# Expert stage of a decoder layer: gate and up products with the tokens as stationary operand, each as three fp32r products

## The chip, the core and the metric

The kernel runs on one core of a Trainium2 chip. The metric is the time of one execution on the device in microseconds; the number shown is the median of three runs. An execution profiled by the hardware gives the trace from which all rows come. Its engines are TensorE (PE, its weight loads PEld), VectorE (DVE), ScalarE (ACT), GpSimd (POOL) and SyncE (SP, which only issues transfers here).

## The reference, cut to what matters

One layer over 512 tokens of width 1024: a modulated input, a joint projection, four kinds of attention with 4 heads of 64 each, gated mixing, an output product, a layer norm, and then a mixture of 16 experts (width 512) of which each token takes two. The change lies in the last part:

```
hid  = silu(h @ w_gate[e]) * (h @ w_up[e])
term = combine[..., e:e + 1] * (hid @ w_down[e])
out  = term if out is None else out + term
```

h is the normed x times (1 + scale2) plus shift2. Only tokens routed to expert e have a weight in `combine` that is not zero, so the kernel computes for each expert its own tokens alone. All is float32. Each expert has three weight matrices of 2 MB (gate and up 1024x512, down 512x1024).

## The kernel before, in words

Each engine has its own program, and semaphores order them. The parts up to the expert stage stay as they are: attention (one mixer of four heads in each turn of a loop, two heads a step) with the joint projection and the mixing gates, the output product, layer norm and router.

Products in the projection are *split products* (L530 to L537): an operand in float32 is written as a high part in fp32r (a rounded copy, by ScalarE, L816) and a low part (the difference, by GpSimd, L1347), and the product is the sum of high x high, high x low and low x high (L534, L535, L536), each one fp32r matmul of 512 moving columns. Products of the expert stage and the output product are plain float32 matmuls. A float32 matmul shows in the trace as two instructions, an fp32r one as one.

After the router the chosen rows of x are scattered by GpSimd into a table in memory with 128 slots for each expert (`x_slots`, L1414). If no expert has more than 128 tokens, each engine takes the second branch of its `If`; the trace shows this branch. There, experts go through two sets of buffers (`slot`), turn by turn.

TensorE for expert e (`sel_expert`, L758): gate and up with the weights as stationary 128x128 tiles and the 128 tokens as moving columns (L768; 4 column tiles x 8 k-chunks x 2 matrices = 64 float32 matmuls, two instructions each), so the hidden tile comes out transposed, as the down product wants it. Then `sel_turn` (L751) transposes the next expert's x (8 transposes, L755). Then down (L779; 8 float32 matmuls of 512 columns) with the hidden tile as stationary operand. ScalarE takes Silu (L907), stores y and loads x two experts ahead (L902, L922). VectorE scales and shifts the transposed x out of PSUM (L1273), multiplies hidden (L1280) and takes y out of PSUM times gate2 (L1288). GpSimd rests, but for scaling `tokens` by alpha at the start (L1431).

SP loads gate and up of expert e+2 when both products of expert e are done (`gu_used`, L455), and down of e+2 when down of e is done (`dn_used`, L459). At the end, rows of y are gathered back: the low slots first, after the store of y(14) (L1435; scaled by ScalarE, L914, and added by GpSimd, L1441), then the high slots, after the store of y(15), and the last layer norm follows on all engines.

## Time and profile before

| | |
|---|---|
| median of 3 runs | 1066.55 us (1066.28 to 1067.62) |
| profiled execution | 1066.84 us, span 1065.0 us |
| TensorE busy | 949.0 us, 89% |
| VectorE, ScalarE, GpSimd busy | 458.1, 258.8, 327.9 us |
| mean granted clock of TensorE | 0.938 |
| DMA | 221.46 MB, 208 GB/s over the span |

The span is the time from the first to the last instruction of the profiled execution; what lies around it makes the rest of its time. Busy time of TensorE counts overlapping matmuls once, and their single durations are longer than the distance of their starts. The expert stage runs from the first gate matmul at 670.29 us to the last y product at 1029.90 us.

### The profile page before, as it was taken

Reading aid. Unit: us, or ns where it says so; the run is one execution under the profiler, and the core shown is the slowest. Engines: PE = TensorE matmul, PEld = TensorE weight load, DVE = VectorE, ACT = ScalarE, POOL = GpSimd, SP = SyncE. Lnnn points to the kernel's source line nnn. Section 1 sums busy time; section 2 is a strip of 40 time slices with the busy share of each in tenths; the row PEclk is TensorE's granted clock in tenths of the full one; section 3 lists DMA queues with packets and bytes.
Section 4 is the critical chain, followed back from the end, with each engine's and each line's share of the span. In section 5 each row is a group of like instructions: output and inputs, shape, how many; then the busy total and the mean of one; then the engine's idle time right before and its main releaser. Section 6 shows DMA issues by size and latency. Waiting matters only on the chain.

```text
span 1065.0 us, 13654 instructions
## 1 busy us (share of the span) xinstructions
PE 949.0 (89%) x5231; PEld 735.3 (69%) x5231; DVE 458.1 (43%) x919; ACT 258.8 (24%) x452; POOL 327.9 (31%) x192
## 2 busy tenths in 40 slices
PE   1699999999999999999999982899999999999960
PEld 1474877787777777787775541778887788877840
DVE  4725935576565846404554473221112211132217
ACT  0234244613552354325450210000000000000011
POOL 0240535384546644563632113300000000000066
PEclk9895999899999999899999995899999999999985
DMA  9930445335552565155544628399988999889543
GB/s 351 279 112 1 129 159 194 133 107 174 187 181 60 167 199 185 47 165 174 179 158 164 237 77 322 101 345 331 349 312 309 333 337 343 332 295 338 195 141 115
DMA packets 131883, 221.46 MB, mean 208 GB/s; under 512 B 8608, under 2 KB 70388, under 8 KB 131592
## 3 DMA queue, kind: packets, MB, share of 16 engines
q1 hardware_dynamic: 124792, 195.83, 53.7%
q10 hardware_dynamic: 4752, 16.78, 3.9%
q0 software_dynamic: 2304, 8.39, 2.2%
q8 instruction: 22, 0.36, 0.1%
q14 instruction: 13, 0.11, 0.0%
HBM read 206.01 MB, written 23.15 MB: 215 GB/s over the span
## 4 chain that ended last, share of the span: by engine, by line
PE 78%; DVE 6%; issue 5%; DMA 3%; ACT 3%; POOL 3%; SPq 0%; POOLq 0%; DVEq 0%; ACTq 0%
PE bank L768 11%; PE tr_both L768 11%; PE bank L779 11%; PE bank L534 9%; PE bank L536 8%; PE bank L535 8%; PE bank L671 5%; PE bank L554 2%; DMA arena<-in_w_ada 2%; PE bank L645 2%; PE bank L646 2%; PE bank L647 2%; PE bank L755 1%; PE bank L619 1%; PE tr_both L606 1%
## 5 line engine op out<-in xcount | busy, mean ns | idle before, releaser
L1347 POOL TENSOR_TENSOR wlo<-arena,whi 128x1024 fp32r<-128x1024 f32 x68 | 168.6, 2483 | 236.8 <-ACT whi L816 236.8
L534 PE MATMUL bank<-h_hi,whi 128*128 128x512 f32 x480 | 195.1, 406 | 7.6 <-DVE h_lo L978 3.3
L536 PE MATMUL bank<-h_hi,wlo 128*128 128x512 f32 x480 | 188.6, 393 | 0.0
L535 PE MATMUL bank<-h_lo,whi 128*128 128x512 f32 x480 | 188.2, 392 | 0.0
L768 PEld LDWEIGHTS bank<-mask_t,arena 128*128 128x128 f32 x1024 | 117.5, 195 | 4.3 <-issue 4.3
L768 PEld LDWEIGHTS tr_both<-mask_t,arena 128*128 128x128 f32 x1024 | 115.6, 192 | 3.8 <-issue 3.8
L768 PE MATMUL bank<-mask_t,arena 128*128 128x128 f32 x1024 | 117.7, 278 | 0.6 <-DVE mask_t L1273 0.6
L768 PE MATMUL tr_both<-mask_t,arena 128*128 128x128 f32 x1024 | 115.6, 275 | 0.0
L779 PE MATMUL bank<-arena,mask_t 128*128 128x512 f32 x256 | 114.1, 598 | 1.6 <-DVE mask_t L1280 0.9
L534 PEld LDWEIGHTS bank<-h_hi,whi 128*128 128x128 f32 x480 | 90.8, 189 | 34.0 <-issue 9.8
L1435 POOL DMA_INDIRECT mixedT<-y_slots,slot_i x4 | 3.9, 970 | 338.1 <-DMA y_slots<-soft 337.1
L536 PEld LDWEIGHTS bank<-h_hi,wlo 128*128 128x128 f32 x480 | 90.8, 189 | 20.0
L535 PEld LDWEIGHTS bank<-h_lo,whi 128*128 128x128 f32 x480 | 91.2, 190 | 17.3
L779 PEld LDWEIGHTS bank<-arena,mask_t 128*128 128x128 f32 x256 | 47.3, 190 | 58.8 <-issue 57.1
L816 ACT ACTIVATE whi<-arena 128x1024 fp32r<-128x1024 f32 x68 | 70.9, 1051 | 0.0
L1061 DVE CUSTOM_DVE_ANT_0 soft<-bank,arena 128x128 f32<-128x128 f32 (+3 forms) x64 | 28.7, 487 | 93.6 <-issue 93.6
L869 ACT ACTIVATE soft<-soft,npeak 128x128 f32<-128x128 f32 (+3 forms) x64 | 35.5, 556 | 96.4 <-PE tr_both L606 62.7
L671 PE MATMUL bank<-arena,mixedT 128*128 128x512 f32 x128 | 56.5, 594 | 2.2 <-issue 2.2
L1280 DVE TENSOR_TENSOR mask_t<-bank,mask_t 128x512 f32<-128x512 f32 x8 | 5.5, 692 | 110.2 <-PE bank L768 110.2
L1390 POOL TENSOR_TENSOR mixedT<-mixedT,soft 128x512 f32<-128x512 f32 x32 | 41.3, 1291 | 37.5 <-DVE soft L1092 35.9
L1280 DVE TENSOR_TENSOR mask_t<-tr_both,mask_t 128x512 f32<-128x512 f32 x8 | 5.5, 692 | 109.4 <-PE tr_both L768 109.4
L852 ACT ACTIVATE bc<-bank 128x512 f32<-128x512 f32 x32 | 18.7, 597 | 134.5 <-PE bank L536 134.5
(175 smaller groups left out, 1148.4 us busy)
## 6 DMA issues: line engine op xcount, KB each, us to landing
arena<-in_w_exp_gate SPq DMA_DIRECT2D x16, 2048.0 KB, 9.1
arena<-in_w_exp_up SPq DMA_DIRECT2D x16, 2048.0 KB, 15.7
arena<-in_w_exp_down SPq DMA_DIRECT2D x16, 2048.0 KB, 14.6
arena<-in_w_ada SPq DMA_DIRECT2D x32, 512.0 KB, 3.7
arena<-in_w_merge_gate SPq DMA_DIRECT2D x32, 512.0 KB, 3.9
arena<-in_w_in SPq DMA_DIRECT2D x28, 512.0 KB, 3.9
arena<-row_bias SPq DMA_DIRECT2D x16, 640.0 KB, 5.1
arena<-in_w_ada SPq DMA_DIRECT2D x8, 1024.0 KB, 12.9
```

The source lines that it names most:

```text
L534: pe.matmul(ps[:], whi[:, slot, k, :], h_hi[:, k, :], start=(k == 0), stop=False)
L535: pe.matmul(ps[:], whi[:, slot, k, :], h_lo[:, k, :], start=False, stop=False)
L536: mm = pe.matmul(ps[:], wlo[:, slot, k, :], h_hi[:, k, :], start=False, stop=(k == KC - 1))
L554: pe.matmul(sc_ps[n % 2][:, 0:P * i + P], qiT[lo:lo + DH, h // 2, i * P:i * P + P], kiT[lo:lo + DH, 0:P * i + P], start=True, stop=True).t ...
L671: mm = pe.matmul(ps[:], mixedT[:, k, t * P:t * P + P], w_o[:, half, k, :], start=(k == 0), stop=(k == KC - 1))
L768: mm = pe.matmul(ps[:, f * P:f * P + P], w[:, k, f * P:f * P + P], hselT[:, k, :], start=(k == 0), stop=(k == KC - 1))
L779: mm = pe.matmul(banks[6 + half][:], sel_hid[:, f, :], w_ed[slot][:, f, 512 * half:512 * half + 512], start=(f == 0), stop=(f == FC - 1))
L816: act.activation(whi[:, j % RING], raw[:, j % RING], ACT.Copy).then_inc(hi_r, 1)
L869: act.activation(prob[:, b, 0:w], logit[:, b, 0:w], ACT.Exp, bias=npeak[:, b:b + 1], accum_out=rsum[:, b:b + 1]).then_inc(exp_r, 1)
L1061: dve.tensor_tensor_reduce(logit[:, b, 0:w], sc_ps[b][:, 0:w], bias_t[:, b, OFF[i]:OFF[i + 1]], SCALE, TAKEN, ALU.add, ALU.max, peak[:, b: ...
L1347: pool.tensor_tensor(wlo[:, slot], raw[:, slot], whi[:, slot].bitcast(F32), ALU.subtract).then_inc(lo_r, 1)
L1390: pool.tensor_tensor(mixedT[:, c, :], mixedT[:, c, :], gated[:, c % 2, :], ALU.add).then_inc(mixed_r, 1)
```

## The change

Gate and up now have the tokens stationary and the weights moving, 512 columns at once, and are split products. Their result is tokens by hidden, so the hidden tile has to be transposed for down. In detail:

- ScalarE writes the high part of each weight matrix in four pieces of 128x1024 (`w_high`) into `w_hi_g` and `w_hi_u`, which lie where `hT` and `mixedT` were, one buffer each. VectorE writes the low part (`w_low`) over the raw weights. TensorE waits for each piece (`w_lo_r`).
- ScalarE, no longer VectorE, scales and shifts the transposed x (`h_sel`) and writes its high part; VectorE its low part (`h_low`).
- TensorE: `sel_product` (8 k-chunks x 3 matmuls), `turn_hid` (4 transposes) and `sel_down_product`. The order for expert e is the first half of gate(e), `turn_hid(e-1)`, the second half, transposes of x(e+1), down(e-1), up(e).
- Gate and up loads have a semaphore each and are issued apart, in the order gate(e+2), down(e+1), up(e+2).
- The low rows of y are gathered into the first expert buffer (`y_low`).

The diff, cut to its core; blocks of removed lines stand in the listing above:

```
+        w_lo = [nc.alloc_sbuf_tensor_at(f"w_lo{i}", [P, 8, 1024], F32R, offset=arena_at + at * 1024)
+                for i, at in enumerate((48, 0))]
...
+        w_hi_g = nc.alloc_sbuf_tensor_at("w_hi_g", [P, 4, 1024], F32R, offset=hT_at)
...
+        w_hi_u = nc.alloc_sbuf_tensor_at("w_hi_u", [P, 4, 1024], F32R, offset=mixed_at)
...
-        hselT = room[:, 0:1024].rearrange("p (k n) -> p k n", k=KC)
-        sel_silu = room[:, 1024:1536]
-        sel_hid = room[:, 1536:2048].rearrange("p (c n) -> p c n", c=FC)
+        hs_hi = [nc.alloc_sbuf_tensor_at(f"hs_hi{i}", [P, KC, P], F32R, offset=mask_at + 4096 * i) for i in range(2)]
+        hs_lo = [nc.alloc_sbuf_tensor_at("hs_lo0", [P, KC, P], F32R, offset=mask_at + 8192),
+                 nc.alloc_sbuf_tensor_at("hs_lo1", [P, KC, P], F32R, offset=bc_at)]
+        sel_silu = room[:, 3072:3584]
+        hselT = bcf[:, 2048:3072].rearrange("p (k n) -> p k n", k=KC)
+        sel_hid = bcf[:, 3072:3584]
+        sel_hidT = bcf[:, 3584:4096].rearrange("p (c n) -> p c n", c=FC)
...
-        y_low = acc
+        y_low = part(48, 16).rearrange("p (t n) -> p t n", t=ST)
...
+            def gate_load(slot, e):
+                src = a["w_exp_gate"][0, bass.ds(e, 1)].rearrange("o (k p) n -> p (o k) n", p=P)
+                sp.dma_start(w_eg[slot], src).then_inc(g_in[slot], 16)
             def up_load(slot, e):
-                for dst, name in ((w_eg, "w_exp_gate"), (w_eu, "w_exp_up")):
-                    src = a[name][0, bass.ds(e, 1)].rearrange("o (k p) n -> p (o k) n", p=P)
-                    sp.dma_start(dst[slot], src).then_inc(gu_in[slot], 16)
+                src = a["w_exp_up"][0, bass.ds(e, 1)].rearrange("o (k p) n -> p (o k) n", p=P)
+                sp.dma_start(w_eu[slot], src).then_inc(u_in[slot], 16)
             def down_load(slot, e):
                 src = a["w_exp_down"][0, bass.ds(e, 1)].rearrange("o (k p) n -> p (o k) n", p=P)
                 sp.dma_start(w_ed[slot], src).then_inc(dn_in[slot], 16)
+            def gate_next(slot, e):
+                sp.wait_ge(g_used, e - 1)
+                gate_load(slot, e)
+            def up_next(slot, e):
+                sp.wait_ge(u_used, e - 1)
+                up_load(slot, e)
+            def down_next(slot, e):
+                sp.wait_ge(dn_used, e - 1)
+                down_load(slot, e)
             sp.wait_ge(logits_r, STEPS * MIXERS)
             sp.wait_ge(rows_full, 4)
+            gate_load(0, 0)
             up_load(0, 0)
             down_load(0, 0)
             sp.wait_ge(pj_full, PJ_END + 8)
+            gate_load(1, 1)
             up_load(1, 1)
             down_load(1, 1)
-            with sp.Fori(1, E // 2) as g:
...
+            gate_next(0, 2)
+            up_next(0, 2)
+            with sp.Fori(1, E // 2 - 1) as g:
+                gate_next(1, 2 * g + 1)
+                down_next(0, 2 * g)
+                up_next(1, 2 * g + 1)
+                gate_next(0, 2 * g + 2)
+                down_next(1, 2 * g + 1)
+                up_next(0, 2 * g + 2)
+            gate_next(1, E - 1)
+            down_next(0, E - 2)
+            up_next(1, E - 1)
+            down_next(1, E - 1)
...
-            def sel_turn(slot, turn):
-                pe.wait_ge(sel_in[slot], 16 * turn + 16)
+            def sel_turn(slot, e):
+                pe.wait_ge(sel_in[slot], 8 * (e - slot) + 16)
                 for k in range(KC):
                     mm = pe.transpose(banks[k // 4][:, (k % 4) * P:(k % 4) * P + P], x_sel[:, slot, k * P:k * P + P], eye[:])
                 mm.then_inc(selt_full, 1)
-            def sel_expert(slot, turn, first=False, last=False):
...
+            def sel_product(ps, slot, e, which, us):
+                w_hi = (w_hi_g, w_hi_u)[which]
+                for u in us:
+                    pe.wait_ge(w_lo_r, 8 * e + 4 * which + u + 1)
+                    for k in (2 * u, 2 * u + 1):
+                        cut = slice(512 * (k % 2), 512 * (k % 2) + 512)
+                        pe.matmul(ps[:], hs_hi[slot][:, k, :], w_hi[:, u, cut], start=(k == 0), stop=False)
+                        pe.matmul(ps[:], hs_lo[slot][:, k, :], w_hi[:, u, cut], start=False, stop=False)
+                        mm = pe.matmul(ps[:], hs_hi[slot][:, k, :], w_lo[slot][:, 4 * which + u, cut],
+                                       start=False, stop=(k == KC - 1))
+                return mm
+            def sel_gate(slot, e, us):
+                if 0 in us:
+                    pe.wait_ge(hs_lo_r, e + 1)
+                    pe.wait_ge(sel_silu_r, e)
+                return sel_product(banks[2], slot, e, 0, us)
+            def sel_up_product(slot, e):
+                pe.wait_ge(sel_hid_r, e)
+                sel_product(banks[3], slot, e, 1, range(4)).then_inc(u_used, 1)
+            def turn_hid(e):
                 pe.wait_ge(sel_hid_r, e + 1)
-                pe.wait_ge(dn_in[slot], 16 * turn + 16)
-                if not first:
-                    pe.wait_ge(y_sel_r, 2 * e)
+                for f in range(FC):
+                    mm = pe.transpose(banks[4][:, f * P:f * P + P], sel_hid[:, f * P:f * P + P], eye[:])
+                mm.then_inc(hidt_full, 1)
+            def sel_down_product(slot, e):
+                pe.wait_ge(hidt_r, e + 1)
+                pe.wait_ge(dn_in[slot], 8 * (e - slot) + 16)
+                pe.wait_ge(y_sel_r, 2 * e)
                 for half in range(2):
                     for f in range(FC):
-                        mm = pe.matmul(banks[6 + half][:], sel_hid[:, f, :], w_ed[slot][:, f, 512 * half:512 * half + 512],
+                        mm = pe.matmul(banks[6 + half][:], sel_hidT[:, f, :], w_ed[slot][:, f, 512 * half:512 * half + 512],
                                        start=(f == 0), stop=(f == FC - 1))
                     mm.then_inc(sel_down if half == 0 else dn_used, 1)
+            def sel_expert(slot, e, last=False):
+                sel_gate(slot, e, (0, 1))
+                turn_hid(e - 1)
+                sel_gate(slot, e, (2, 3)).then_inc(g_used, 1)
+                if not last:
+                    sel_turn(1 - slot, e + 1)
+                sel_down_product(1 - slot, e - 1)
+                sel_up_product(slot, e)
             pe.wait_ge(most_r, 1)
             most_pe = pe.value_load(most_i[0:1, 0:1], min_val=0, max_val=S)
@@ -791,13 +859,16 @@
                         expert(slot, 2 * g + slot, g)
             with pe.Else():
                 sel_turn(0, 0)
-                sel_expert(0, 0, first=True)
...
+                pe.wait_ge(hs_lo_r, 1)
+                sel_product(banks[2], 0, 0, 0, range(4)).then_inc(g_used, 1)
+                sel_turn(1, 1)
+                sel_product(banks[3], 0, 0, 1, range(4)).then_inc(u_used, 1)
+                with pe.Fori(0, E // 2 - 1) as g:
+                    sel_expert(1, 2 * g + 1)
+                    sel_expert(0, 2 * g + 2)
+                sel_expert(1, E - 1, last=True)
+                turn_hid(E - 1)
+                sel_down_product(1, E - 1)
...
-            def sel_expert(slot, turn, last=False, e_last=False):
...
+            def w_high(slot, e, which):
+                act.wait_ge((g_in, u_in)[which][slot], 8 * (e - slot) + 16)
+                src = (w_eg, w_eu)[which][slot]
+                for u in range(4):
+                    act.activation((w_hi_g, w_hi_u)[which][:, u, :], src[:, 2 * u:2 * u + 2, :].rearrange("p k n -> p (k n)"),
+                                   ACT.Copy).then_inc(w_hi_r, 1)
+            def h_sel(slot, e):
+                act.wait_ge(selt_full, e + 1)
+                for k in range(KC):
+                    act.activation(hselT[:, k, :], banks[k // 4][:, (k % 4) * P:(k % 4) * P + P], ACT.Identity,
+                                   bias=ada_c[:, 3, k:k + 1], scale=ada_c[:, 4, k:k + 1]).then_inc(hsel_r, 1)
+                act.wait_ge(hsel_r, KC * e + KC)
+                act.activation(hs_hi[slot][:], hselT, ACT.Copy).then_inc(hs_hi_r, 1)
+            def silu_of(e):
+                act.wait_ge(g_used, e + 1)
+                act.activation(sel_silu, banks[2][:], ACT.Silu).then_inc(sel_silu_r, 1)
+            def y_store(slot, e):
                 act.wait_ge(y_sel_r, 2 * e + 2)
                 act.dma_start(y_rows[:, bass.ds(e, 1), :].rearrange("p o n -> p (o n)"), y_sel[:, slot]).then_inc(y_out[slot], 16)
+            def sel_expert(slot, e, load=True):
+                act.wait_ge(u_used, e)
+                w_high(slot, e, 1)
+                silu_of(e)
+                h_sel(1 - slot, e + 1)
+                if load:
+                    sel_load(1 - slot, e + 3)
+                w_high(1 - slot, e + 1, 0)
+                y_store(1 - slot, e - 1)
...
+                w_high(0, 0, 0)
                 act.wait_ge(scattered, 16 * 2 * ST)
                 sel_load(0, 0)
                 sel_load(1, 1)
-                with act.Fori(0, E // 2 - 1) as g:
...
+                w_high(0, 0, 1)
+                h_sel(0, 0)
+                sel_load(0, 2)
+                silu_of(0)
+                h_sel(1, 1)
+                sel_load(1, 3)
+                w_high(1, 1, 0)
+                with act.Fori(0, E // 2 - 2) as g:
+                    sel_expert(1, 2 * g + 1)
+                    sel_expert(0, 2 * g + 2)
+                sel_expert(1, E - 3, load=False)
+                sel_expert(0, E - 2, load=False)
+                act.wait_ge(u_used, E - 1)
+                w_high(1, E - 1, 1)
+                silu_of(E - 1)
+                y_store(0, E - 2)
+                for t in range(ST):
+                    act.wait_ge(y_low_in[t], 16)
+                    act.activation(y_low[:, t, :], y_low[:, t, :], ACT.Copy, scale=wt[:, 0, t:t + 1]).then_inc(y_scaled, 1)
+                for h in range(2):
+                    act.wait_ge(y_sel_r, 2 * (E - 1) + 1 + h)
+                    cut = slice(512 * h, 512 * h + 512)
+                    act.dma_start(y_rows[:, E - 1, cut], y_sel[:, 1, cut]).then_inc(y_out[1], 16)
...
-            def sel_hsel(e_done):
...
+            def w_low(slot, e, which, us):
+                src = (w_eg, w_eu)[which][slot]
+                for u in us:
+                    dve.wait_ge(w_hi_r, 8 * e + 4 * which + u + 1)
+                    dve.tensor_tensor(w_lo[slot][:, 4 * which + u, :], src[:, 2 * u:2 * u + 2, :].rearrange("p k n -> p (k n)"),
+                                      (w_hi_g, w_hi_u)[which][:, u, :].bitcast(F32), ALU.subtract).then_inc(w_lo_r, 1)
+            def h_low(slot, e):
+                dve.wait_ge(hs_hi_r, e + 1)
+                dve.tensor_tensor(hs_lo[slot][:], hselT, hs_hi[slot][:].bitcast(F32), ALU.subtract).then_inc(hs_lo_r, 1)
+            def hid_of(e):
                 dve.wait_ge(sel_silu_r, e + 1)
-                dve.wait_ge(gu_used, e + 1)
-                dve.tensor_tensor(sel_hid.rearrange("p c n -> p (c n)"), banks[3 + 2 * slot][:], sel_silu, ALU.mult)\
-                   .then_inc(sel_hid_r, 1)
+                dve.wait_ge(u_used, e + 1)
+                dve.tensor_tensor(sel_hid, banks[3][:], sel_silu, ALU.mult).then_inc(sel_hid_r, 1)
+            def hid_t(e):
+                dve.wait_ge(hidt_full, e + 1)
+                dve.tensor_copy(sel_hidT.rearrange("p c n -> p (c n)"), banks[4][:]).then_inc(hidt_r, 1)
+            def y_of(slot, e, half):
+                dve.wait_ge((sel_down, dn_used)[half], e + 1)
+                dve.tensor_tensor(y_sel[:, slot, 512 * half:512 * half + 512], banks[6 + half][:],
+                                  bc[:, 1, 512 * half:512 * half + 512], ALU.mult).then_inc(y_sel_r, 1)
+            def sel_expert(slot, e, kept=True, last=False):
+                w_low(slot, e, 1, (0, 1))
+                hid_t(e - 1)
+                w_low(slot, e, 1, (2, 3))
+                if kept:
+                    dve.wait_ge(y_out[1 - slot], 8 * (e - 3 - (1 - slot)) + 16)
                 if not last:
-                    sel_hsel(e + 2)
...
+                    h_low(1 - slot, e + 1)
+                y_of(1 - slot, e - 1, 0)
+                if not last:
+                    w_low(1 - slot, e + 1, 0, (0, 1))
+                y_of(1 - slot, e - 1, 1)
+                if not last:
+                    w_low(1 - slot, e + 1, 0, (2, 3))
+                hid_of(e)
...
+                w_low(0, 0, 0, range(4))
+                w_low(0, 0, 1, range(4))
+                h_low(0, 0)
+                h_low(1, 1)
+                w_low(1, 1, 0, range(4))
+                hid_of(0)
+                sel_expert(1, 1, kept=False)
+                sel_expert(0, 2, kept=False)
                 with dve.Fori(1, E // 2 - 1) as g:
-                    for slot in range(2):
-                        sel_expert(slot, g)
-                sel_expert(0, E // 2 - 1)
-                sel_expert(1, E // 2 - 1, last=True)
+                    sel_expert(1, 2 * g + 1)
+                    sel_expert(0, 2 * g + 2)
+                sel_expert(1, E - 1, last=True)
+                hid_t(E - 1)
+                dve.wait_ge(y_out[1], 8 * (E - 4) + 16)
+                for half in range(2):
+                    y_of(1, E - 1, half)
```

## Rows read from the trace of the kernel before

**Rows 1.** The page: busy share by engine, and the chain that ended last by engine.

```profile
PE 949.0 (89%) x5231; PEld 735.3 (69%) x5231; DVE 458.1 (43%) x919; ACT 258.8 (24%) x452; POOL 327.9 (31%) x192
...
PE 78%; DVE 6%; issue 5%; DMA 3%; ACT 3%; POOL 3%; SPq 0%; POOLq 0%; DVEq 0%; ACTq 0%
```

**Rows 2.** Windows, columns as headed: one period, and the stretch of the start.

```profile
core 0: us, PE busy (x) PEld busy (x) DVE busy (x) ACT busy (x) POOL busy (x), PEclk, DMA share, GB/s
753.88:776.24 22.36, 22.30 (x155) 18.24 (x154) 4.72 (x12) 1.88 (x2) 0.00 (x0) 1.00 0.89 329
...
660.00:680.00 20.00, 11.68 (x77) 11.31 (x78) 2.64 (x8) 1.60 (x2) 11.02 (x4) 0.64 0.26 96
```

**Rows 3.** Timeline (start, duration, engine, line, names, count): one period, TensorE.

```profile
753.54 1.04 PE L755 MATMUL bank<-eye,soft 128*128 128x128 f32 x8
...
754.64 7.13 PE L779 MATMUL bank<-arena,mask_t 128*128 128x512 f32 x16
...
761.60 14.45 PE L768 MATMUL bank<-mask_t,arena 128*128 128x128 f32 x128
...
775.89 1.04 PE L755 MATMUL bank<-eye,soft 128*128 128x128 f32 x8
```

**Rows 4.** Timeline, TensorE, projection: first and last of 41 starts.

```profile
129.62 0.39 PE L535 MATMUL bank<-h_lo,whi 128*128 128x512 f32 x1
...
138.69 0.40 PE L536 MATMUL bank<-h_hi,wlo 128*128 128x512 f32 x1
```

**Rows 5.** Groups by form, ScalarE, VectorE, GpSimd: busy us, mean ns | idle before.

```profile
L816 ACT ACTIVATE whi<-arena 128x1024 fp32r<-128x1024 f32 x68 | 70.9, 1051 | 0.0
...
L907 ACT ACT_TABLE_LOAD x7 | 9.0, 1283 | 116.9 <-DVE soft L1288 96.8 <-issue 20.0
...
L852 ACT ACT_TABLE_LOAD x3 | 3.8, 1283 | 0.1
...
L1288 DVE TENSOR_TENSOR soft<-bank,bc 128x512 f32<-128x512 f32 x32 | 22.1, 692 | 64.1 <-PE bank L779 64.1
...
L1133 DVE SCALAR_TENSOR_TENSOR tokens<-tokens,rstd,bc 128x1024 f32<-128x1024 f32 x4 | 5.1, 1285 | 3.1 <-POOL rstd L1403 3.1
...
L1347 POOL TENSOR_TENSOR wlo<-arena,whi 128x1024 fp32r<-128x1024 f32 x68 | 168.6, 2483 | 236.8 <-ACT whi L816 236.8
```

**Rows 6.** Timeline, ScalarE: the eight scaled copies of one token tile.

```profile
624.22 2.90 ACT L894 ACTIVATE hT<-tr_both,ada_c 128x128 f32<-128x128 f32 x8 [7.22 <-PE tr_both L681]
```

**Rows 7.** One line, VectorE (ns min/median/max); GpSimd's timeline beside it.

```profile
L978 DVE TENSOR_TENSOR h_lo<-mixedT,h_hi x8: 678/682/2839, 43.9 to 52.4; 128x512 fp32r<-128x512 f32 x8
...
44.54 5.60 POOL L1347 TENSOR_TENSOR wlo<-arena,whi 128x1024 fp32r<-128x1024 f32 x2 [42.84 <-ACT whi L816]
```

**Rows 8.** Windows of 2.2 us: first and last of seven full slices, and the next.

```profile
758.35:760.59 2.24, 2.24 (x6) 0.96 (x6) 0.69 (x1) 0.00 (x0) 0.00 (x0) 1.00 1.03 388
...
771.77:774.00 2.23, 2.23 (x23) 2.23 (x22) 0.00 (x0) 0.00 (x0) 0.00 (x0) 1.00 1.03 421
774.00:776.24 2.24, 2.24 (x23) 2.24 (x22) 0.07 (x1) 0.00 (x0) 0.00 (x0) 1.00 0.21 84
```

**Rows 9.** Timeline, start of the expert stage.

```profile
664.23 0.88 ACTq L902 DMA_DIRECT2D soft<-x_slots  x2
664.28 11.02 POOL L1431 TENSOR_SCALAR tokens<-tokens 128x1024 f32<-128x1024 f32 x4 [4.49 <-DMA x_slots<-tokens,slot_i]
...
667.72 1.97 PE L755 MATMUL bank<-eye,soft 128*128 128x128 f32 x8 [14.77 <-DMA soft<-x_slots]
...
670.29 16.50 PE L768 MATMUL bank<-mask_t,arena 128*128 128x128 f32 x128 [0.60 <-DVE mask_t L1273]
```

**Rows 10.** Timeline, end of the expert stage.

```profile
1008.35 0.36 ACTq L922 DMA_DIRECT2D y_slots<-soft  x1
...
1018.14 9.28 POOL L1441 TENSOR_TENSOR tokens<-tokens,mixedT 128x1024 f32<-128x1024 f32 x4 [0.90 <-ACT mixedT L914]
...
1029.90 0.69 DVE L1288 TENSOR_TENSOR soft<-bank,bc 128x512 f32<-128x512 f32 x1 [2.67 <-PE bank L779]
1032.90 0.95 POOL L1435 DMA_INDIRECT arena<-y_slots,slot_i  x1 [5.48 <-DMA y_slots<-soft]
```

80 lines of the change are left out of this document (16 added, 64 removed).

## The prediction

> **What bounds the kernel now.** I read the page's busy shares and its chain of waits first, then a table of windows over the expert stage, then one expert's period in the timeline, and last the prices of single operations. TensorE is busy for 89% of the span and stands for 78% of the chain that ended last [rows 1]. In the expert stage it never rests: in one period, from the gate load of expert e+2 at 753.88 us to the next at 776.24 us, it is busy for 22.30 of 22.36 us at granted clock 1.00 (2.4 GHz), while VectorE works 4.72 us, ScalarE 1.88 us or less, GpSimd nothing, and the DMA engines are busy to 0.89 [rows 2]. The timeline splits the period by starts on TensorE: 1.10 us from the eight transposes of x to the down product (753.54 to 754.64), 6.96 us for the 16 down matmuls (to 761.60), 14.29 us for the 128 matmuls of gate and up (to 775.89) [rows 3]. Gate and up are therefore 64% of a TensorE-bound period. The DMA engines come close behind: they idle only about 3 to 4 us in each period, and that sets how much a shorter period can bring.
>
> **Gate and up.** Removed: 128 instructions in 14.29 us, 0.112 us each. Added: two products of 8 k-chunks by 3 terms, 48 fp32r matmuls with a 128x128 stationary and 512 moving columns. The projection already runs this form: from 129.62 to 138.69 us there are 41 starts in an unbroken row, 40 intervals, 0.2268 us each, though each is shown as 0.39 us long because they overlap [rows 4]. 48 x 0.2268 = 10.88 us. Who multiplies the busy time by the count (48 x 0.39) would get 18.7 us and a slower kernel; the starts decide. The form of operands is the same, so I allow only 10.8 to 11.3 us.
>
> **Other TensorE work.** Down keeps 6.96 us and the x transposes 1.10 us. Four transposes of the hidden tile are new: half of 1.10, 0.55 us. That is 19.49 us; the product kinds alternate more often, but half the 1.10 us pieces is already change of kind, so I take **19.5 us** a period (19.3 to 20.0).
>
> **ScalarE.** Per expert: eight 128x1024 splits at 1.051 us [rows 5] = 8.4; the eight scaled copies of x, moved here from VectorE, 2.9 us [rows 6]; their high part 1.05; Silu 0.60; two DMA issues 0.7; in all 13.7 us. A table load costs 1.28 us; the one at L907 comes 7 times for 16 experts, at the head of the loop, and the mixers' loop pays one at its first Copy (L852, 3 times) although the Copy needs no special function [rows 5]. The new loop begins with Copy and goes on to Silu, so I count up to two loads per pair of experts, one before Silu in the chain below. 15 us is under 19.5.
>
> **VectorE.** Nine subtractions of 128x1024 (four and four of weights, one of x), three products and a copy of 512 columns at 0.69. No row of VectorE shows this subtraction at this width. Lower bound: the same subtraction over 512 columns, median 0.682 us [rows 7], so 1.2 us for two of them less a fixed part; a three-operand operation over 1024 takes 1.285 when nothing disturbs it [rows 5]. Upper bound: the identical form on GpSimd, 2.48 us [rows 5]. I take 1.25, nearest to the two rows of VectorE itself. 9 x 1.25 + 4 x 0.69 = 14.0 us, under 19.5.
>
> **Does the chain across engines fit?** It starts when gate(e) ends and frees its high half. Table load and Silu 2.0 us; copies of x(e+1) 2.9 (the transposes end at 1.1, so they wait for Silu, not for x); high part 1.1; load issue 0.4; the first weight split 1.05, so 7.5 us. VectorE meanwhile subtracts x and takes the first y half, then four weight subtractions with the second y half among them: 7.5 + 4 x 1.25 + 0.7, some 13.9 us with the handoffs. TensorE, by then through x transposes, down and up, wants the first half of the weights at 13.5 and the second at 16.7. First half ready 10.8, last 13.9: slack 2.7 us. The up weights have 13 us of slack, because their high buffer is free from the end of up(e-1). So nothing new waits in the steady state. If the slack goes, what is late next is the second half of the gate product, behind which stand x transposes, down and up on TensorE's queue, and through them the loads on SP.
>
> **SP and the loads.** One period moves 3 x 2.097 MB of weights and 2 x 0.524 MB of x and y, 7.34 MB; over 22.36 us that is the 329 GB/s of [rows 2]. At 19.5 us it needs 376. In the seven slices of one period in which data flow throughout, 388 GB/s in the first and 421 in the last, the mean is 403, and the next slice falls to 84 because nothing is queued [rows 8]. Gate and up are now freed apart, and gate, down and up loads are issued at three points about 8, 6 and 6 us apart instead of two, so the gap is filled: 7.34 / 403 = 18.2 us. The load with least room (up) is issued 19.5 us before its use and needs some 8. Not bound, but at 94%. The Trainium skill, DMA: Bandwidth & Descriptors, in its opening table, puts HBM at about 358 GB/s per core; 7.34 MB at that is 20.5 us, an estimate from that page, 14 us in all over the sum below before any slack is used. The slices above disagree with it, as this one core runs alone; it speaks for the first rival.
>
> **The start.** Now: POOL and the x loads begin at 664.2 us when the scatter has landed, transposes at 667.72, the gate product at 670.29 [rows 9]. After: ScalarE splits gate(0) under the scatter. VectorE's four subtractions of it fall on GpSimd's descriptor writing; this costs from 0 to 5 us (4 x 1.25), I take 1. Then GpSimd's four scalings of tokens, 11.02 us, 2.78 each, collide with VectorE's subtractions of up(0). When the two collide in [rows 7], a 0.68 us subtraction takes up to 2.84 us, about one GpSimd operation: they alternate. So the first fp32r matmul needs 4 x 2.78 + 4 x 1.25 + 1.25 = 17.4 us from 665.3, that is 682.7 instead of 670.3. Without the collision ScalarE ends it: 664.2 + 0.9 + 4.2 + 2.9 + 1.1 + 1.3, 674.9. I take 682.7 and keep 675 as the other end. The product starts cold as now: clock 0.64 over 660 to 680 [rows 2], 16.50 us in place of 14.45 [rows 3, 9], so 2.05 more: gate(0) 5.44 + 2.05, ended at 690.2. Here the whole chain above lies bare, in the order x, then all four gate subtractions, then the hidden product: 2.0 + 2.9 + 1.1 + 0.4 + 1.05 + 4 x 1.25 + 0.7 + 0.55, then the last 2.72 of the gate product, 16.5 us: gate(1) ends at 706.7.
>
> **The end.** 14 periods of 19.5 bring gate(15) to 979.7; down(14) ends at 986.8 and y(14) is stored at 987.7, where it was 1008.35. From that store to the end of GpSimd's last addition of the low rows there are now 19.1 us (1018.14 + 9.28), hidden by up(15) and down(15), and the high gathers start at 1032.90, 3.0 us after the last y product at 1029.90 [rows 10]. After: up 5.5, hidden product, transposes and copy 2.7, down 7.0 and 3.7 to store and land, 18.9 us: the additions now end last by a hair. High gathers at 1006.9, 26.0 us earlier; behind them nothing changes. The profiled execution took 1066.84 us, 1.84 more than its span of 1065.0, and lies 0.29 above the median of 1066.55. 1066.84 - 26.0 = 1040.8; I forecast **1041 us**.
>
> **Rivals.** *Loads become the bound.* For it: 0.89 busy at 329 GB/s would be 370 at 1.00 [rows 2], so 19.85 us; halfway between the period's mean of 329 and the first full slice's 388 [rows 8] lies 358, so 20.5. Against: 403 over seven slices. Times 1041 + 14 x 0.35 = 1046 and 1041 + 14 x 1.0 = 1055, less what slack takes away. It would decide from 376 GB/s down. *Small waits at each handoff.* A period now has five changes between product kinds and three engines in a ring; 0.5 to 1 us a period would give 1048 to 1055. Against: today's period has 0.06 us idle. *The start is cheaper.* If VectorE and GpSimd do not alternate, 7 to 8 us go: 1033. *The split on VectorE is the bound, and the kernel slower.* If a 1024-wide subtraction costs what GpSimd's does, 9 x 2.48 + 2.8 = 25.1 us a period, 14 x 5.6 = 78 more: 1119. It becomes the bound above 1.86 us each, and the kernel is slower above 2.04 (a period of 21.4, 26 / 14 over 19.5). For it only the other engine's row and the contended ones; GpSimd has no work between 680 and 1012. *The change doesn't do what it says*: if the branch taken were the one for overfull experts, nothing would move; the trace shows L768 running, not that branch, so this has no chance worth counting.
>
> **How the numbers follow.** Forecast (1036 to 1046) 0.50; loads bound 0.14; handoffs 0.17; cheaper start 0.12; VectorE bound or another chain above 21.4 us 0.05; between 1056 and break-even 0.02. The range 1031 to 1056 leaves out less than 0.2. A measurement of this kernel tells 0.2%, 2 us, from no change: faster 0.94, same 0.01, slower 0.05.
>
> **What would show it.** Right: starts of the fp32r matmuls in the expert stage 0.227 apart; a period of 19.5 us; DMA share near 0.97 and 376 GB/s; VectorE 14 and ScalarE 14 to 15 us a period; first fp32r matmul near 683. Wrong: TensorE idle before the second half of gate behind VectorE (the chain), or waiting together with ScalarE for the up weights with DMA share 1.0 (the loads); a subtraction above 1.9 us; clock below 1.00 in mid-stage.

## The result, and the profile after

The changed kernel takes 1026.87 us (median of 4 runs, 1025.70 to 1027.76) against 1067.09 us for the kernel before in the same series: a ratio of 0.9621, 95% interval 0.9606 to 0.9636. It is faster, and by more than forecast: 40 us instead of 26, and 4 us below the lower end of the range. The profiled execution took 1026.51 us, its span is 1024.7 us.

First the page after, its rows of busy time, of the chain, and of the three groups that answer to [rows 1, 5]:

```profile
PE 901.2 (88%) x4015; PEld 656.2 (64%) x4015; DVE 590.9 (58%) x951; ACT 437.8 (43%) x718; POOL 329.7 (32%) x192
...
PE 75%; DVE 7%; issue 6%; ACT 4%; DMA 3%; POOL 3%; SPq 0%; POOLq 0%; DVEq 0%; ACTq 0%
...
L1380 DVE TENSOR_TENSOR w_lo<-arena,w_hi_u 128x1024 fp32r<-128x1024 f32 x64 | 76.9, 1244 | 10.0 <-ACT w_hi_u L980 10.0
L1380 DVE TENSOR_TENSOR w_lo<-arena,w_hi_g 128x1024 fp32r<-128x1024 f32 x64 | 75.0, 1215 | 1.2 <-ACT w_hi_g L980 1.2
L980 ACT ACTIVATE w_hi_g<-arena 128x1024 fp32r<-128x1024 f32 x64 | 62.2, 1042 | 9.2 <-DVE most_i L1342 9.2
```

VectorE has taken on 133 us of work and ScalarE 179, and TensorE's share is still 88%. VectorE's subtraction of 1024 columns, which the trace of before did not have, takes 1.215 us for the gate pieces, which no work of GpSimd disturbs; ScalarE's piece takes 1.042, as before. Next the windows, with one period between two gate loads, beside a stretch of ten periods:

```profile
core 0: us, PE busy (x) PEld busy (x) DVE busy (x) ACT busy (x) POOL busy (x), PEclk, DMA share, GB/s
700.00:900.00 200.00, 200.00 (x787) 137.57 (x786) 134.31 (x137) 129.90 (x192) 0.00 (x0) 1.00 1.03 380
813.51:832.62 19.11, 19.11 (x79) 13.26 (x78) 12.95 (x14) 12.25 (x19) 0.00 (x0) 1.00 1.03 380
```

TensorE works through all 200.00 us at clock 1.00. A period is 19.11 us where it was 22.36 [rows 2]; VectorE 12.95 us and ScalarE 12.25 us of it. The DMA engines are at share 1.03 with 380 GB/s, where 0.89 and 329 stood. The same period in the timeline of TensorE, at the points where the kind of product changes (start, duration, engine, line, names, count):

```profile
813.17 1.03 PE L799 MATMUL bank<-eye,soft 128*128 128x128 f32 x8
814.04 7.03 PE L837 MATMUL bank<-arena,bc 128*128 128x512 f32 x16
...
820.51 0.79 PE L809 MATMUL bank<-w_hi_u,hs_hi 128*128 128x512 f32 x1
821.14 0.40 PE L810 MATMUL bank<-w_hi_u,hs_lo 128*128 128x512 f32 x1
...
828.86 0.40 PE L811 MATMUL bank<-w_lo,hs_hi 128*128 128x512 f32 x1
829.09 0.60 PE L828 MATMUL tr_both<-eye,bc 128*128 128x128 f32 x4
829.45 0.48 PE L809 MATMUL bank<-w_hi_g,hs_hi 128*128 128x512 f32 x1
829.77 0.39 PE L810 MATMUL bank<-w_hi_g,hs_lo 128*128 128x512 f32 x1
...
832.29 1.03 PE L799 MATMUL bank<-eye,soft 128*128 128x128 f32 x8
```

From start to start: transposes of x 0.87 us, down 6.47 to the first matmul of up, whose own start is 0.63 us ahead of the next where 0.227 is usual; up and the first half of gate to 829.09; hidden transposes 0.36; the second half 2.84. The start of the stage and its end, the answer to [rows 9, 10], on all engines (start, duration, engine, line, names, count, and in brackets the idle time before and what ended it):

```profile
664.29 11.66 POOL L1566 TENSOR_SCALAR tokens<-tokens 128x1024 f32<-128x1024 f32 x4 [3.28 <-DMA x_slots<-tokens,slot_i]
...
666.25 6.31 DVE L1380 TENSOR_TENSOR w_lo<-arena,w_hi_u 128x1024 fp32r<-128x1024 f32 x4 [4.94 <-ACT w_hi_u L980]
667.73 1.97 PE L799 MATMUL bank<-eye,soft 128*128 128x128 f32 x8 [14.81 <-DMA soft<-x_slots]
...
673.76 1.52 DVE L1385 TENSOR_TENSOR hs_lo<-bc,hs_hi 128x1024 fp32r<-128x1024 f32 x1 [1.21 <-ACT hs_hi L990]
675.34 0.80 PE L809 MATMUL bank<-w_hi_g,hs_hi 128*128 128x512 f32 x1 [5.64 <-DVE hs_lo L1385]
...
683.67 1.04 PE L799 MATMUL bank<-eye,soft 128*128 128x128 f32 x8
```

```profile
973.91 0.34 ACTq L998 DMA_DIRECT2D y_slots<-soft  x1
...
992.77 0.95 POOL L1570 DMA_INDIRECT arena<-y_slots,slot_i  x1 [1.04 <-DMA y_slots<-soft]
```

The first fp32r product starts at 675.34 us, not at 682.7. y(14) is stored at 973.91 where it was 1008.35, and the high gathers begin at 992.77 where it was 1032.90.

### The profile page after: what moved, and what is told of

It is laid out like the page before. It is cut to its first block, busy times and chain, and to the rows that moved or that the text cites. A ratio compares the mean times of both kernels' runs of the same rounds, so it can differ in the third digit from the quotient of the medians.

```text
span 1024.7 us, 11655 instructions
## 1 busy us (share of the span) xinstructions
PE 901.2 (88%) x4015; PEld 656.2 (64%) x4015; DVE 590.9 (58%) x951; ACT 437.8 (43%) x718; POOL 329.7 (32%) x192
## 4 chain that ended last, share of the span: by engine, by line
PE 75%; DVE 7%; issue 6%; ACT 4%; DMA 3%; POOL 3%; SPq 0%; POOLq 0%; DVEq 0%; ACTq 0%
PE bank L837 11%; PE bank L576 9%; PE bank L578 9%; PE bank L577 9%; PE bank L809 6%; PE bank L810 6%; PE bank L811 6%; PE bank L713 5%; PE bank L596 2%; DMA arena<-in_w_ada 2%; PE bank L687 2%; PE bank L688 2%; PE bank L689 2%; PE bank L799 1%; PE bank L661 1%
## 5 line engine op out<-in xcount | busy, mean ns | idle before, releaser
L837 PE MATMUL bank<-arena,bc 128*128 128x512 f32 x256 | 114.3, 600 | 0.8 <-DVE bc L1394 0.8
L1570 POOL DMA_INDIRECT arena<-y_slots,slot_i x8 | 7.7, 957 | 303.7 <-DMA y_slots<-soft 301.9
L811 PE MATMUL bank<-w_lo,hs_hi 128*128 128x512 f32 x256 | 101.0, 394 | 0.0
L980 ACT ACTIVATE w_hi_u<-arena 128x1024 fp32r<-128x1024 f32 x64 | 62.5, 1048 | 70.8 <-PE bank L811 63.9
L837 PEld LDWEIGHTS bank<-arena,bc 128*128 128x128 f32 x256 | 48.1, 192 | 55.8 <-issue 54.7
L1380 DVE TENSOR_TENSOR w_lo<-arena,w_hi_u 128x1024 fp32r<-128x1024 f32 x64 | 76.9, 1244 | 10.0 <-ACT w_hi_u L980 10.0
L1380 DVE TENSOR_TENSOR w_lo<-arena,w_hi_g 128x1024 fp32r<-128x1024 f32 x64 | 75.0, 1215 | 1.2 <-ACT w_hi_g L980 1.2
L980 ACT ACTIVATE w_hi_g<-arena 128x1024 fp32r<-128x1024 f32 x64 | 62.2, 1042 | 9.2 <-DVE most_i L1342 9.2
L1385 DVE TENSOR_TENSOR hs_lo<-bc,hs_hi 128x1024 fp32r<-128x1024 f32 x16 | 19.9, 1244 | 76.1 <-ACT hs_hi L990 76.1
L809 PE MATMUL bank<-w_hi_g,hs_hi 128*128 128x512 f32 x128 | 52.7, 412 | 6.7 <-DVE hs_lo L1385 5.6
```

The source lines that it names most:

```text
L809: pe.matmul(ps[:], hs_hi[slot][:, k, :], w_hi[:, u, cut], start=(k == 0), stop=False)
L811: mm = pe.matmul(ps[:], hs_hi[slot][:, k, :], w_lo[slot][:, 4 * which + u, cut], start=False, stop=(k == KC - 1))
L837: mm = pe.matmul(banks[6 + half][:], sel_hidT[:, f, :], w_ed[slot][:, f, 512 * half:512 * half + 512], start=(f == 0), stop=(f == FC - 1))
L980: act.activation((w_hi_g, w_hi_u)[which][:, u, :], src[:, 2 * u:2 * u + 2, :].rearrange("p k n -> p (k n)"), ACT.Copy).then_inc(w_hi_r, 1)
L1380: dve.tensor_tensor(w_lo[slot][:, 4 * which + u, :], src[:, 2 * u:2 * u + 2, :].rearrange("p k n -> p (k n)"), (w_hi_g, w_hi_u)[which][:, ...
```

## The experiments

All kernels start from the changed one unless said otherwise. The same code ahead of the expert stage ends up to 2 us apart from one execution to the next (the first scatter of the third tile starts between 652.85 and 656.41 us), so starts are compared by their distance to that scatter, which for the first fp32r product is 20.34 us in the changed kernel (675.34 less 655.00).

### Does GpSimd hold the start up? no_scaling and two_inputs

no_scaling leaves out the scaling of all columns but one; two_inputs leaves out the whole scaling and adds a table in its place.

```
-  pool.tensor_scalar(tokens[:, t, :], tokens[:, t, :], ALPHA, None, ALU.mult)
+  pool.tensor_scalar(tokens[:, t, 0:1], tokens[:, t, 0:1], ALPHA, None, ALU.mult)      # no_scaling
+  pool.tensor_tensor(tokens[:, t, :], tokens[:, t, :], bc[:, 5, :], ALU.add)           # two_inputs
```

> The changed kernel, but GpSimd scales only one column of each token tile at the start of the expert stage, so the scaling by alpha of the other 1023 is left out. In the changed kernel the first fp32r product of the experts starts at 675.3 us; VectorE's four subtractions of up(0) took 6.31 us there under GpSimd's 11.66 us. Theory A (a GpSimd operation with one tensor input hardly holds VectorE up; ScalarE's copies set the start): the four subtractions take 4.7 to 5.0 us, the start moves by at most 0.4 us, to 674.9 to 675.3, and the time by no more than that. Theory B (they alternate, as predicted, and the start hangs on it): the start moves earlier by more than 2 us.

> The changed kernel, but GpSimd's four operations at the start add a row table to the tokens (two tensor inputs) in place of the scaling by alpha (one input), so the scaling is left out. Theory A (what decides the collision is whether both operations read two tensors): VectorE's four subtractions of up(0) now alternate with GpSimd's and take 9 to 12 us in place of 6.31, the last up to 3 us; the first fp32r product starts near 679 to 681 in place of 675.3, and the time grows by 3 to 5 us. Theory B (it depends on something else, such as the width or the fp32r output): the subtractions stay under 7 us and the start at 675.3.

Timeline of no_scaling, then of two_inputs, at the start:

```profile
664.10 4.63 DVE L1380 TENSOR_TENSOR w_lo<-arena,w_hi_u 128x1024 fp32r<-128x1024 f32 x4 [4.94 <-ACT w_hi_u L980]
...
672.98 0.80 PE L809 MATMUL bank<-w_hi_g,hs_hi 128*128 128x512 f32 x1 [5.34 <-DVE hs_lo L1385]
```

```profile
662.97 12.21 POOL L1566 TENSOR_TENSOR tokens<-tokens,bc 128x1024 f32<-128x1024 f32 x4 [3.28 <-DMA x_slots<-tokens,slot_i]
...
664.92 11.34 DVE L1380 TENSOR_TENSOR w_lo<-arena,w_hi_u 128x1024 fp32r<-128x1024 f32 x4 [4.94 <-ACT w_hi_u L980]
...
676.18 1.21 DVE L1385 TENSOR_TENSOR hs_lo<-bc,hs_hi 128x1024 fp32r<-128x1024 f32 x1
677.45 0.80 PE L809 MATMUL bank<-w_hi_g,hs_hi 128*128 128x512 f32 x1 [8.86 <-DVE hs_lo L1385]
```

Without the scaling, the four subtractions take 4.63 us and the first product comes 672.98 - 652.85 = 20.13 us after the scatter, 0.2 us less than with it. (The time of 1024.37 us of that single run is lower by more; the stretch ahead of the stage was 2.15 us shorter in it. Each of these two kernels ran once.) With two tensor inputs on GpSimd, everything else unchanged, the same four subtractions take 11.34 us in place of 6.31, GpSimd's four operations 12.21, and the first product comes after 677.45 - 653.68 = 23.77 us, 3.4 us later. That is less than the 4 to 6 us that I had expected, and the gate product then took 7.24 us (677.45 to 684.69) in place of 8.33, so that gate(1) ends only 2.4 us later than in the changed kernel, counted from the scatter; 1027.73 us. Theory A holds in the main: beside a two-input operation of GpSimd, VectorE's two-input subtraction takes turns with it (median 3.36 us for one subtraction, 3.32 for one operation of GpSimd), and beside a one-input operation of the same width it takes 1.2 to 2.1 us. The two operations of GpSimd also differ in kind (a scaling and an addition), and no run here separates that from the number of inputs.

### The half clock at the start: warm_clock, early_start, early_start_8

```
+  for _ in range(13): pe.matmul(banks[7][:], ones[:], bc[:, 1, 0:512], start=True, stop=True)
   sel_turn(0, 0)
+  for _ in range(5): pe.matmul(banks[7][:], ones[:], bc[:, 1, 0:512], start=True, stop=True)
```

> The changed kernel with matmuls that nothing reads on TensorE while it waits for the first x tile (13 float32 products of 512 columns) and between the transposes and the first fp32r product (5 more). The first gate product took 8.33 us (675.34 to 683.67) against 5.6 warm. Theory A (the half clock alone makes it long, and all of it lies on the path): gate(0) takes 5.4 to 5.7 us and the whole becomes 2.5 to 3 us shorter, 1024 us. Rival: the chain of ScalarE and VectorE behind it sets gate(1) in any case from loads or from their own work, and under 1 us is won.

The gate product of expert 0 then takes 5.6 us (676.61 to 682.23), but the 26 warming instructions ran to 670.2 us, past the arrival of x, and the first product starts 22.43 us after the scatter, 2.1 us later. gate(1) ends 43.2 us after the scatter in place of 43.8, so 0.6 us is left, and the times cannot tell that: 1027.25 us, ratio 0.9635 (0.9612 to 0.9658). The expected 2.5 to 3 us did not come, and the rival is left open; the size of the half clock is shown: 8.33 us against 5.6 for the same 24 matmuls.

early_start adds to this (2 warming products behind the transposes) the split of x in two halves for expert 0, and an order:

```
+  act.activation(hs_hi[0][:, 0:4, :], hselT[:, 0:4, :], ACT.Copy).then_inc(hh_half, 1)    # after four copies
...
+  dve.tensor_tensor(hs_lo[0][:, 0:4, :], hselT[:, 0:4, :], hs_hi[0][:, 0:4, :].bitcast(F32), ALU.subtract)
...
-  w_low(1, 1, 0, range(4))
-  hid_of(0)
+  w_low(1, 1, 0, (0, 1))
+  hid_of(0)
+  w_low(1, 1, 0, (2, 3))
```

> The changed kernel with the warming matmuls (13 and 2) and, for expert 0 alone, the high and low parts of x in two halves, so that TensorE begins after the first half; and VectorE makes hidden(0) after the second, not the fourth, gate subtraction of expert 1. Expected: start of the first fp32r product 672.5 in place of 675.3, gate(0) 5.6 in place of 8.3 us, gate(1) ended 10 to 11 us earlier counted with 0.5 to 1 for the new order, where the changed kernel has 698.7: so 692 to 693; all of it carried to the end: 6 to 7 us less, 1020 to 1021 us. Rival: the alpha additions and gathers at the end, or the loads of experts 2 and 3, which are then asked for earlier but land when they did, take half of it back: 1023 to 1024.

> As early_start, but 8 warming products ahead of the first x tile in place of 13. There the 26 instructions ran from 657.88 to 672.17, while the x tile was there some 3 us after its load was issued, at about 667.6: the transposes were 4.5 us late. Ten instructions fewer at 0.4286 us are 4.3 us. Expected: transposes at 667.7 to 668.2, first fp32r product near 672, clock still full, and 3.5 to 4.3 us less than early_start, 1019 to 1020 us. Rival: the clock falls in the gaps that open, and the first product is long again: 1021 to 1023.

early_start: 1023.21 us, ratio 0.9600 (0.9580 to 0.9621). The warming again ended late, the x transposes came at 672.17 and the first product at 676.19, 21.39 us after the scatter, 1.0 later than in the changed kernel. early_start_8, with 8 warming products: 1022.81 us, ratio 0.9582 (0.9564 to 0.9599), its interval wholly under that of the changed kernel, and the best time here of a kernel that leaves nothing out. I had expected 1020 to 1021 and 1019 to 1020; both gained less, and the two are alike. The timeline of early_start_8 at the first product, and its windows (columns as above, the granted clock third from the end), say why:

```profile
674.30 0.50 PE L811 MATMUL bank<-w_hi_g,hs_hi 128*128 128x512 f32 x1 [2.65 <-DVE hs_lo L1466]
...
675.16 0.63 PE L811 MATMUL bank<-w_hi_g,hs_hi 128*128 128x512 f32 x1
675.59 0.63 PE L812 MATMUL bank<-w_hi_g,hs_lo 128*128 128x512 f32 x1
```

```profile
668.00:674.00 6.00, 3.65 (x15) 1.60 (x13) 6.00 (x5) 5.94 (x13) 6.00 (x3) 1.00 0.22 89
674.00:678.50 4.50, 4.20 (x11) 3.31 (x12) 1.81 (x2) 1.53 (x2) 3.04 (x2) 0.62 0.35 120
678.50:681.50 3.00, 3.00 (x14) 2.40 (x13) 0.00 (x0) 0.00 (x0) 0.00 (x0) 1.00 0.00 0
```

TensorE had run at the granted clock 1.00 (2.4 GHz) from 668 to 674, then stood 2.65 us idle (the wait in the first row, for VectorE's low part), was given 0.62 over the next 4.5 us, with starts 0.43 us apart, and 1.00 again. The product starts 2.1 us earlier than in the changed kernel, counted from the scatter, and its fourth to eleventh matmuls run at the low clock; the whole takes 7.2 us in place of 8.3. In early_start the wait ahead of the first product was 1.27 us, and the clock stayed at 1.00 from 672 to 682. gate(1) ends 39.4 us after the scatter in early_start_8 (SP asks for the next gate weights then), 40.9 in early_start and 43.8 in the changed kernel. So in early_start_8 the start gave 4.4 us by these marks and 4 by the medians, 0.4% of the time: 3.2 by the end of gate(0), and 1.2 between there and the end of gate(1), where the new order of the hidden product lies.

### What fp32r gives by itself: plain_float32

```
-  pe.matmul(ps[:], hs_hi[slot][:, k, :], w_hi[:, u, cut], start=(k == 0), stop=False)
-  pe.matmul(ps[:], hs_lo[slot][:, k, :], w_hi[:, u, cut], start=False, stop=False)
-  mm = pe.matmul(ps[:], hs_hi[slot][:, k, :], w_lo[slot][:, 4 * which + u, cut], start=False, stop=(k == KC - 1))
+  mm = pe.matmul(ps[:], hsel2[slot][:, k, :], w[:, k, :], start=(k == 0), stop=(k == KC - 1))
```

> Half of the change alone: tokens stationary and weights moving as in the changed kernel, with its order of work, but gate and up as plain float32 products (8 k-chunks each, two instructions a chunk) and no splits on ScalarE and VectorE; the copies of x go to two buffers. Theory A (starts of a 512-column float32 instruction 0.4286 us apart as in down): gate and up 32 x 0.4286 = 13.7 us, a period of 0.87 + 6.87 + 13.7 + 0.36 + 0.2 = 22.0 us against 22.36 before and 19.12 after, so nearly all of the gain comes from fp32r; time about 1062 to 1066 less some 2 us for the start, 1060. Rival (the new roles of the operands bring the gain, by fewer weight loads): a period under 20.5 us and a time under 1045.

```profile
807.90 1.04 PE L800 MATMUL bank<-eye,soft 128*128 128x128 f32 x8
808.77 7.03 PE L834 MATMUL bank<-arena,bc 128*128 128x512 f32 x16
815.64 10.46 PE L810 MATMUL bank<-arena,mask_t 128*128 128x512 f32 x24
825.94 0.60 PE L825 MATMUL tr_both<-eye,bc 128*128 128x128 f32 x4
826.38 3.60 PE L810 MATMUL bank<-arena,mask_t 128*128 128x512 f32 x8
```

These rows are TensorE's timeline; up and the first half of gate have 24 instructions in 10.30 us, 0.429 us each. The period is 21.9 us, 0.46 less than before; TensorE works all of it and VectorE only 2.77 us. The time is 1064.45 us, ratio 0.9977 (0.9965 to 0.9988). Theory A holds for the period. The time I had expected was 4.5 us too low: 14 x 0.46 gives 6.4 us, and the new order pays most of it back, as the first product waits for all copies of x, and the last hidden tile's transposes and copy lie bare; the first product comes 17.5 us after the scatter, where the kernel before has 15.3, and the last y product comes at 1028.50 us, only 1.4 before [rows 10]. So of the 40 us, new operand roles and order bring about 2 by themselves, and the split product on top of them the rest.

### What comes next under TensorE: two_terms and one_term

```
-  pe.matmul(ps[:], hs_lo[slot][:, k, :], w_hi[:, u, cut], start=False, stop=False)      # two_terms
```

> The changed kernel without the low part of x times the high part of the weights: two fp32r matmuls a chunk, 32 an expert; ScalarE and VectorE still make all parts. TensorE alone would need 19.12 - 16 x 0.2268 = 15.5 us a period. Theory A (the loads are the next bound, at the 403 GB/s of seven full slices): 18.2 us, DMA share 1.03 or more, TensorE waits for weights; time near 1012. Theory B (the loads top out at the 380 GB/s that the changed kernel shows at share 1.03): 19.1 to 19.3 us, no gain at all. Theory C (a ring of ScalarE and VectorE is next): 15.5 to 17.5 us with DMA below 1.0.

> The changed kernel with only the high part of x times the low part of the weights: one fp32r matmul a chunk, 16 an expert; the other products are left out. TensorE alone would need 11.9 us a period. If the loads are the bound with two terms already, this runs with the same period as that one (within 0.2 us). If the ring of ScalarE and VectorE bounds that one, this one is shorter by no more than 1 to 2 us, and stays above VectorE's 12.9 us of work.

Windows of two_terms over ten periods and one_term's, then the longest waits for another engine in two_terms from 700 to 900 us (us in total, times, longest). Each kernel ran once; one_term leaves out the low part of x and the high part of the weights, and its result is not that of the layer:

```profile
700.00:900.00 200.00, 179.92 (x667) 116.15 (x665) 143.30 (x146) 134.98 (x201) 0.00 (x0) 0.97 1.04 395
763.79:779.27 15.48, 15.48 (x63) 10.26 (x62) 10.45 (x11) 10.03 (x16) 0.00 (x0) 1.00 1.04 397
779.27:796.73 17.46, 15.80 (x63) 10.31 (x62) 12.06 (x13) 10.20 (x17) 0.00 (x0) 1.00 1.04 400
```

```profile
700.00:900.00 200.00, 152.37 (x490) 86.38 (x489) 144.26 (x147) 134.39 (x201) 0.00 (x0) 0.90 1.03 394
```

```profile
ACT w_hi_u L979 <- DMA arena<-in_w_exp_up: 49.0, 8, 7.6
...
PE bank L836 <- DVE bc L1393: 19.9, 7, 3.9
```

Two terms run at 15.5 us a period while data last, and at 18.01 us on average over eleven periods (710.11 to 908.21 us; theory A said 18.2; 395 GB/s against 403); 1004.34 us. One term needs 17.93 us, the same; 1003.47 us. Both show DMA share 1.03 or more. In two_terms ScalarE waits up to 7.6 us for up weights, and TensorE up to 3.9 for the copy of the hidden tile, which stands behind the low parts of up on VectorE. Theory A holds. With its full product, TensorE's period lies only 1.1 us above this bound.

### Gate weights freed early: loads_together

```
   def gate_next(slot, e):
-      sp.wait_ge(g_used, e - 1)
+      sp.wait_ge(u_used, e - 1)
```

> The changed kernel, but SP issues the gate load of expert e+2 only when up(e) is done, not when gate(e) is done: gate, down and up loads go out in one burst a period. Theory A (freeing gate early is what fills the gap of the DMA engines): the gate weights land about 6 us before ScalarE wants them less queueing of 10 us, so ScalarE waits up to 4 us, of which the chain's slack of 3 us hides most; a period of 19.1 to 20.5 us, time 1027 to 1045. Rival (two buffers give enough room anyway): period 19.12, time unchanged.

```profile
ACT w_hi_u L980 <- DMA arena<-in_w_exp_up: 72.4, 9, 8.8
...
DVE w_lo L1380 <- ACT w_hi_u L980: 32.7, 10, 4.4
```

1038.58 us, ratio 0.9735 (0.9715 to 0.9754). Over twelve periods (713.83 to 956.40 us, the ends of up(1) and up(13)) one takes 20.2 us on average, at DMA share 0.96 and 353 GB/s from 700 to 900. The early release is worth 1.1 us a period, and 12 us in all by the medians. One detail of my theory falls: ScalarE waits for the up weights, the last of the burst, 72.4 us in 9 waits, and not for gate's.

### How long is the chain? chain_plus_3, chain_plus_10, copies_on_vector

```
+  for j in range(10):      # 3 in chain_plus_3; between h_sel and w_high of the gate
+      act.activation(kiT[:], bc[:, 1, 0:512], ACT.Copy).then_inc(pad_r, 1)
+      act.wait_ge(pad_r, 10 * e + (j + 1 - 10))
```

> The changed kernel with three extra 512-column copies on ScalarE between the x copies and the gate splits of each expert, each waited for, about 2.1 us in all, into a tile that nothing reads. In the changed kernel the last gate subtraction ends at 825.2 and hidden, needed at 829.1, follows it and the end of up(e) at 826.6, so I read a slack of about 3 us. Expected: the period stays at 19.1 to 19.2 us. If it grows by the 2 us, the chain and not TensorE's own work sets the period.

> The same with ten such copies, about 7 us. Expected from a slack of 3 us: the period grows by 4 us, to 23 us, and perhaps 1 more where TensorE's waits bring its clock down; with a slack above 7 us it would stay at 19.1.

> One part undone: VectorE scales and shifts the transposed x as before the change (8 operations, about 2.7 us), and ScalarE only makes its high part. VectorE's work in a period grows from 12.9 to 15.6 us, ScalarE's falls from 12.3 to 9.4. Theory A (both have room under TensorE's 19.12 us and the chain is no longer than before): the period stays at 19.1 and the time within 1 us, perhaps earlier at the start by the 0.3 us that VectorE's copies are shorter. Rival (VectorE's own order is tight): the chain grows, 0.5 us or more a period, 1034 us or more.

With three copies the period stays 19.11 us; 1025.44 us. With ten, 6.6 us of them, it is 21.84 us and the time 1062.25: 2.73 us of the 6.6 come through, so the chain had some 3.9 us of slack, where I had read 3. (Both kernels ran once.) The longest waits of the ten (700 to 900 us) are where the chain says:

```profile
DVE w_lo L1384 <- ACT w_hi_g L981: 52.2, 9, 5.8
...
PE tr_both L829 <- DVE bc L1394: 14.2, 9, 1.6
```

TensorE waits for the hidden tile, up to 1.6 us, behind VectorE, which waits for ScalarE's splits. The clock stayed at 1.00, so the extra microsecond that I allowed for it did not come. In copies_on_vector, VectorE scales x again: 1026.89 us, ratio 0.9625 (0.9597 to 0.9652), period 19.11. Who makes these copies does not matter here.

## Why the prediction was wrong, step by step

Two terms of the sum were sized too high: the start, by an alternation of VectorE and GpSimd that did not come, and the period, by a row of 1.10 us that held a wait.

**What held.** TensorE bounds both kernels. Its fp32r matmuls start 0.2268 us apart [rows 4] in the expert stage too, and 48 of them make 10.9 us. ScalarE and VectorE fit under the period (12.3 and 13.0 against 13.7 to 15 and 14.0 forecast). The chain across engines has slack, 3.9 us by chain_plus_10 where 2.7 were forecast. The DMA engines reach the rate that 19.1 us needs, and their own bound lies no more than 1.1 us below. Here the figure of about 358 GB/s for one core, in the opening table of the Trainium skill's DMA: Bandwidth & Descriptors, does not decide: the changed kernel moves 380 GB/s over ten periods and two_terms 395. The end went as worked out: 7.8 us from the end of gate(15) to the store of y(14), 18.9 from there to the gathers, where 8.0 and 19.2 stood.

**The start (missed by 7.4 us).** The step was that VectorE's subtractions alternate with GpSimd's scaling, taken from a row where GpSimd ran a two-input subtraction [rows 7]. The scaling has one input. The four subtractions took 6.31 us in place of 16 by alternation, and ScalarE's copies set the start at 675.34, the other end of my own bracket (675). two_inputs shows that with two inputs the rule of [rows 7] would have been right in kind, though the four would have taken 11.3 us and not 16. I had both ends and took the wrong one, by the row whose widths matched, not its operands.

**The period (missed by 5.4 us).** 19.50 were forecast and 19.11 measured, 14 times. Measured are 0.87 us for the transposes of x and 0.36 for those of the hidden tile, in place of 1.10 and 0.55: 0.42 too much in sum, against which down, gate and up took 0.05 more. The step that failed was to take the 1.10 us of [rows 3] for the price of eight transposes and of a change of kind. Two rows of the trace of before, in that same piece, show what else it held; the piece in plain_float32 stands above (807.90 to 808.77):

```profile
753.81 0.69 DVE L1280 TENSOR_TENSOR mask_t<-tr_both,mask_t 128x512 f32<-128x512 f32 x1 [13.67 <-PE tr_both L768]
...
754.63 0.30 PEld L779 LDWEIGHTS bank<-arena,mask_t 128*128 128x128 f32 x2 [0.29 <-issue]
```

Before, down takes the hidden tile of the same expert. VectorE finishes it at 754.50 us, 0.96 after the transposes began, and down's first weights, which are this tile, are loaded at 754.63. In the changed order down takes the tile of the expert before, which has long been ready. plain_float32, with float32 products on both sides and the new order, has 0.87 us, as the changed kernel. So some 0.23 us of the 1.10 were a wait for VectorE that the new order removes; that all of it is this wait is my reading of these starts, as no run changes the order alone. I charged it again, halved, to the hidden transposes. The table loads that I put into the loop at both kinds of function never came: ScalarE loads one table in the whole stage (673.75 us). They were on the slack, so they cost nothing in the sum.

**Expert 1 (1.5 us) and the cold product.** From the end of gate(0) to the end of gate(1) 15.0 us passed in place of 16.5: no table load (1.3), and pieces of 0.97 and 1.16 us from start to start in place of 1.05 and 1.25. Against this, gate(0) took 8.33 us, not 7.5: at half the clock the fp32r product lost 2.7 us, more than the 2.05 that the float32 product had lost. I carried that loss over as a fixed number of microseconds, but the half clock lasted longer. Two windows show it, of before and of after (columns as in the windows above; the granted clock is the third from the end):

```profile
670.30:674.30 4.00, 4.00 (x19) 4.00 (x20) 2.07 (x7) 0.00 (x0) 4.00 (x2) 0.50 0.02 4
```

```profile
675.30:680.80 5.50, 5.46 (x13) 4.30 (x14) 0.00 (x0) 0.00 (x0) 0.65 (x1) 0.50 0.01 4
```

Half of the 4 us that the product before spent at clock 0.50 is 2.0, near the 2.05 lost there, and half of the 5.5 us after is 2.75, near the 2.7.

Sum: -7.4 + 0.8 - 1.5 - 5.4 - 0.5 at the end = -14.0 us, and 1040.8 - 14.0 = 1026.8, against 1026.51 of the profiled execution. The mechanism was right for the steady state: TensorE bounds it, and the price of the split product came out. It was wrong at the start, where the alternation did not happen, and the period's term was sized too high; both errors pointed the same way. The range was wrong because its lower side took only the start into account: 1033 for a cheap start, and nothing for a period below 19.3.

**The rivals.** Loads as the bound: not at 19.1 us, though only 1.1 us below. Handoff waits: none in the steady state; TensorE idles 0.00 us in 200. The cheap start was right, with the price foreseen (7 to 8 us; 7.4 came), but alone it gives 1033. VectorE as the bound: a subtraction takes 1.22 us, near the lower bound.

## What to carry to other kernels

Price a matmul by the distance between starts in an unbroken row of its kind, and a change of kind by a row where exactly these two kinds meet, and look in such a row for what else ends in it: here 0.23 us of 1.10 were a wait for another engine that the new order removes. An error of this kind is paid in every period. When two engines collide in a row, note the number of tensor inputs on both sides before carrying the price over. In a kernel whose operand buffers are freed in turn, free each at its own last use: here taking that back cost 12 us of the 40, since the loads were within 1.1 us a period of becoming the bound.
